# Stage changes re-ordered, and h2 transposed ahead of y in the mixer's chunks

**Profile.** How to read it: one execution, slowest core, us unless ns; L and a number is a source line. 1 busy time by engine, 2 the same in 40 slices (tenths; PEclk the granted TensorE clock), 3 DMA queues, 4 the chain that set the end, 5 groups by cost and what they waited for, 6 DMA issues and landing times. The chain is left out here.

```text
span 2102.3 us, 26900 instructions
## 1 busy us (share of the span) xinstructions
PE 2071.3 (99%) x10031; PEld 1736.4 (83%) x10031; DVE 1441.7 (69%) x1993; ACT 914.2 (43%) x1557; POOL 412.9 (20%) x252
## 2 busy tenths in 40 slices
PE   9999999999999999899999899999999999999998
PEld 8897878879788888688888788888788888888887
DVE  6897999889467777876666866666654535624285
ACT  6632434343444445644555644554331313313163
POOL 0000000000002322332332322332263034400012
PEclk9999999999999999999999999999999999999999
DMA  5121212113556975855446655445766455443376
GB/s 202 31 86 52 63 41 86 46 49 108 181 181 186 269 232 172 265 179 157 138 147 188 228 165 163 140 139 178 256 230 241 170 200 195 165 167 134 140 251 219
DMA packets 254144, 338.55 MB, mean 161 GB/s; under 512 B 11584, under 2 KB 195648, under 8 KB 240192
## 3 DMA queue, kind: packets, MB, share of 16 engines
q1 hardware_dynamic: 221376, 315.80, 45.5%
q10 hardware_dynamic: 32384, 20.98, 3.2%
q0 software_dynamic: 256, 0.07, 0.0%
HBM read 225.58 MB, written 111.21 MB: 160 GB/s over the span
## 5 line engine op out<-in xcount | busy, mean ns | idle before, releaser
L1972 PE MATMUL psum<-x_hi,w_hi_P 128*128 128x512 f32 x896 | 351.2, 392 | 11.2 <-DVE x_lo L1916 8.5
L2190 PE MATMUL psum<-w_hi,hid_hi 128*128 128x512 f32 x896 | 348.7, 389 | 1.8 <-DVE hid_lo L2068 1.8
L1972 PE MATMUL psum<-x_lo,w_hi_P 128*128 128x512 f32 x896 | 350.3, 391 | 0.0
L1972 PE MATMUL psum<-x_hi,w_lo_P 128*128 128x512 f32 x896 | 350.2, 391 | 0.0
L2190 PE MATMUL psum<-w_hi,hid_lo 128*128 128x512 f32 x896 | 348.6, 389 | 0.0
L2190 PE MATMUL psum<-w_lo,hid_hi 128*128 128x512 f32 x896 | 348.6, 389 | 0.0
L2068 DVE TENSOR_TENSOR hid_lo<-hid_raw,hid_hi 128x1024 fp32r<-128x1024 f32 x112 | 176.6, 1613 | 207.0 <-ACT hid_hi L2063 207.0
L2063 ACT ACTIVATE hid_hi<-hid_raw 128x1024 fp32r<-128x1024 f32 x112 | 113.0, 1051 | 343.0 <-DMA hid_raw<-scratch_hid 342.9
L1885 POOL TENSOR_TENSOR w_raw<-w_raw 128x512 f32<-128x512 f32 x128 | 180.0, 1426 | 412.9 <-DVE w_lo_P L1898 367.7
L1898 DVE TENSOR_TENSOR w_lo_P<-w_raw,w_hi_P 128x512 fp32r<-128x512 f32 x224 | 182.6, 827 | 107.6 <-ACT w_hi_P L1894 104.6
L1894 ACT ACTIVATE w_hi_P<-w_raw 128x512 fp32r<-128x512 f32 x224 | 136.7, 628 | 255.8 <-PE psum L1972 250.4
(11 more groups left out here) (284 smaller groups left out, 3812.5 us busy)
## 6 DMA issues: line engine op xcount, KB each, us to landing
scratch_hid<-stage SPq DMA_DIRECT2D x224, 256.0 KB, 3.7
hid_raw<-scratch_hid SPq DMA_DIRECT2D x56, 1024.0 KB, 4.8
w_raw<-in_w SPq DMA_DIRECT2D x52, 1024.0 KB, 5.1
w_grain<-in_w SPq DMA_DIRECT2D x48, 512.0 KB, 5.3
x_raw<-scratch_h2s SPq DMA_DIRECT2D x14, 1024.0 KB, 8.4
w_raw<-in_w_in SPq DMA_DIRECT2D x22, 512.0 KB, 3.6
scratch_h2s<-h2s SPq DMA_DIRECT2D x8, 1280.0 KB, 10.7
scratch_qk<-qout ACTq DMA_DIRECT2D x16, 512.0 KB, 3.3
```

What stands on the lines that cost most here:

```text
L1972: mm = nc.tensor.matmul(psum[:, bank_1(op, g), :], l, r, start=kt == 0 and i == 0, stop=kt == 3 and i == 2)
L2190: mm = nc.tensor.matmul(psum[:, bank, :], l, r, start=f == 0 and k == 0, stop=f == NFP - 1 and k == 2)
```

**Timings so far.**

- median of 3 runs: 2101.05 us (2100.6 to 2102.07)
- the profiled execution: its time, its span: 2104.1 us, 2102.3 us
- TensorE (PE) busy: 2071.3 us, 99% of the span
- VectorE (DVE) busy: 1441.7 us, 69%
- ScalarE (ACT) busy: 914.2 us, 43%
- GpSimd (POOL) busy: 412.9 us, 20%
- TensorE's granted clock, mean: 0.996

**Task.**

```python
h_in = rms_norm(x, pre_mix_norm_w)
proj = h_in @ w_in                      # q, k, v, o, gates, conv value and gate
h = mlstm_chunkwise(q, k, v, i, f)      # 4 heads x 128, 16 chunks of 128 tokens
y_mlstm = sigmoid(o) * head_norm(h) * mlstm_norm_w
y_conv = silu(group_norm(causal_conv31(val * sigmoid(gate))))
y = concat(y_mlstm, y_conv) @ w_out
x = x + rms_norm(y, post_mix_norm_w)
h2 = rms_norm(x, pre_mlp_norm_w)
m = square(relu(h2 @ w_ff1)) @ w_ff2    # 1024 -> 4096 -> 1024
x = x + rms_norm(m, post_mlp_norm_w)
```

**Change tried.** No operation is added or taken away; orders within the engines' programs are changed, and with them a few waits.

- In each chunk TensorE transposes h2 of three chunks back before this chunk's y, no longer after it.
- At the change from phase a to b, the wait for phase a's last stores (`th_out`) and the split of chunk 1's convolution part (`yc_high`, `yc_low`) come after the head roots and the normalising of chunk 1 on ScalarE and VectorE. VectorE waits for the stores right before it writes y of chunk 1.
- At the change from b to c, VectorE makes the low part of P1's tokens after the two `post_scale` of that chunk. GpSimd combines the last pair of h2 after the weights of group 3, no longer ahead of those of group 2, and its sums are stored at group 2, no longer at 0.
- At the change of token halves, ScalarE and VectorE split the tokens of a slot ahead of the weights (and, in slot 3, ahead of ScalarE's `relu_square` and VectorE's `combine`). GpSimd's weights of group 17 wait for the low part of P5's tokens, no longer of P4's.
- In the mixer GpSimd's early combinations of group 0 are spread over every other chunk.

```diff
@@ -1370,10 +1370,11 @@
                     scale_q(pool, c)
                 if c == NCH + 3:
                     prefetch["combine"](pool, 1)
-                if c >= 5 and c % 2 == 1:
+                elif c >= 5 and c % 2 == 1:
                     combine_h2(pool, (c - 5) // 2)
-                if NCH // 2 + 2 <= c < NCH // 2 + 6:
-                    prefetch["combine"](pool, 0, [c - NCH // 2 - 2])
+                if c % 2 == 0 and NCH // 2 + 2 <= c <= NCH:
+                    prefetch["combine"](pool, 0, [(c - NCH // 2 - 2) // 2])
+            late["last_sums"] = lambda pool: combine_h2(pool, NPAIR - 1)
 
         def tensor_parts(pe):
             def scores(c):
@@ -1469,12 +1470,12 @@
                         pe.wait_ge(sem["evac"][e], evacs(N_SLOTS - 1, e))
                 if c + 1 < NCH:
                     scores(c + 1)
-                if c < NCH:
-                    transpose_y(c)
                 if c == NCH + 1:
                     prefetch["start"](pe, OPS[:1])
                 if 3 <= c < NCH + 2:
                     transpose_h2(c - 3)
+                if c < NCH:
+                    transpose_y(c)
                 if 1 <= c <= NCH:
                     project(c - 1, 1)
                 if c == NCH + 1:
@@ -1559,13 +1560,14 @@
 
         def scalar(act):
             do = scalar_parts(act)
-            for k in range(2):
-                act.wait_ge(sem["th_out"][k], 16 * th_stores(N_SLOTS - 1, k))
-            do["yc_high"](1)
             for c in range(1, NCH + 3):
                 if c < NCH:
                     do["denominators"](c)
                     do["head_roots"](c)
+                if c == 1:
+                    for k in range(2):
+                        act.wait_ge(sem["th_out"][k], 16 * th_stores(N_SLOTS - 1, k))
+                    do["yc_high"](1)
                 if c + 1 < NCH:
                     weights(act, c + 1)
                 if c + 1 < NCH:
@@ -1640,6 +1642,9 @@
                 link(nc.vector.tensor_tensor(s_h, rs_h, rden, ALU.mult))
                 if c >= 1:
                     dve.wait_ge(sem["y_t"], c)
+                if c == 1:
+                    for k in range(2):
+                        dve.wait_ge(sem["th_out"][k], 16 * th_stores(N_SLOTS - 1, k))
                 for h in range(H):
                     i = nc.vector.tensor_scalar(y_of(c)[:, h * P:(h + 1) * P], head_ps(2, h)[:, 0:HD],
                                                 aggr[:, 2 * h:2 * h + 1], s_h[:, h:h + 1], ALU.subtract, ALU.mult)
@@ -1707,11 +1712,12 @@
         def vector(dve):
             do = vector_parts(dve)
             prefetch["eps"](dve)
-            do["yc_low"](1)
             for c in range(1, NCH + 3):
                 if c < NCH:
                     do["update_state"](c)
                     do["normalise_heads"](c)
+                if c == 1:
+                    do["yc_low"](1)
                 if c + 1 < NCH:
                     exponents(dve, c + 1)
                 if c == NCH + 1:
@@ -1725,8 +1731,6 @@
                     do["weigh"](c + 1)
                 if c < NCH:
                     do["y_low"](c)
-                if c == NCH - 1:
-                    prefetch["low_x"](dve, "P1")
                 if c == NCH + 1:
                     prefetch["low_x"](dve, "P6")
                     do["sum_squares"](NCH - 1)
@@ -1737,6 +1741,8 @@
                 if 1 <= c <= NCH:
                     do["post_scale"](c - 1, 0)
                     do["post_scale"](c - 1, 1)
+                if c == NCH - 1:
+                    prefetch["low_x"](dve, "P1")
                 if c + 1 < NCH:
                     do["yc_low"](c + 1)
             late["evacuate"] = lambda: do["evacuate_h2"](NCH - 1)
@@ -1875,7 +1881,7 @@
 
         pool.wait_ge(sem["w1_in"], 16 * (g + 1))
         if g == NFP + 1:
-            pool.wait_ge(sem["xs_lo"], x_count("P4", 1, 1))
+            pool.wait_ge(sem["xs_lo"], x_count("P5", 1, 1))
         for i in parts:
             op, a, b = T_1[i]
             if g >= 1:
@@ -2104,7 +2110,7 @@
                 load_x(sp, "P3", 1)
             if g + 2 < NGRP:
                 load_w1(sp, g + 2)
-            if g == 0:
+            if g == 2:
                 late["store_sums"](NPAIR - 1)
             if g == NFP - 1:
                 load_x(sp, OPS[3], 1)
@@ -2157,6 +2163,8 @@
     def gpsimd(pool):
         for g in range(2, NGRP):
             combine_w1(pool, g)
+            if g == 3:
+                late["last_sums"](pool)
         for op in OPS_2[1:]:
             add_grains(pool, op)
         for i in range(0, 2 * NPAIR, 2):
@@ -2219,6 +2227,8 @@
                 nc.scalar.activation(c_1[:], ps1("P1", g), ACT.Copy).then_inc(sem["copy"], 1)
                 if g >= 1:
                     late_squares(g - 1)
+            if (g, s) in x_later:
+                high_x(act, x_later[(g, s)], 1)
             if g + 1 < NGRP:
                 high_w1(act, OPS[s - 1], g + 1)
             if s == 3:
@@ -2233,8 +2243,6 @@
                 relu_square(c_11, "11", "C11", g, quad("P1", g))
             if s == 7:
                 relu_square(c_21, "21", "C21", g, c_21[:])
-            if (g, s) in x_later:
-                high_x(act, x_later[(g, s)], 1)
 
         def late_squares(g):
             relu_square(c_7, "22", "C22", g, quad("P4", g))
@@ -2345,12 +2353,12 @@
                 gather("C22", c_7, c_7, "P5", g)
                 gather("V", c_x, c_x, "P5", g)
                 gather("C12", c_x, c_x, "P3", g)
+            if (g, s) in x_later:
+                low_x(dve, x_later[(g, s)], 1)
             if g + 1 < NGRP:
                 low_w1(dve, OPS[s - 1], g + 1)
             if s == 3 and g >= 1:
                 combine(g - 1)
-            if (g, s) in x_later:
-                low_x(dve, x_later[(g, s)], 1)
 
         def read(n):
```

**After the run.** Run time went down by 0.78%.

The kernel after takes 2085.26 us (median of 4 runs, 2084.46 to 2085.39), beside 2101.56 us for the kernel before on the same chip (4 runs, 2100.6 to 2102.28): 16.3 us less, ratio 0.9922 with a 95% interval from 0.9905 to 0.9939. It is faster, and inside the range that was forecast (2081 to 2093, likeliest 2086.5).

What follows compares the result with a forecast made beforehand. TensorE, busy 99% of the span, bounds the kernel; gains 6.3 + 3 + 2.1 + 1.5 + 4.8 + 1.3 = 19 us, less 2.1, 1.5 and perhaps 1, leave 14 to 15: 2086.5 us, range 2081 to 2093.

Steps and rivals of the forecast that it cites:

- four named waits: TensorE's waits that the moved work feeds: x_lo 8.5 us, y 5.3, c_x 2.1, t_post 1.3, 17.2 together.
- the tokens at the change of halves: P5's tokens come ahead of VectorE's four sums, GpSimd behind; TensorE's 6.3 us wait and about 3 us of clock go.
- What was to be given back there: At the token halves, group 17's gather into c_x comes late: 2.1 us of wait and 1.5 of clock lost.
- GpSimd's h2 sums: Near 891 us, sums slowing VectorE move to a calmer group; 2.1 us c_x wait and 1.5 of clock go.
- The waits for y: 2.7 us at phase a to b goes, h2 transposes fill the rest in chunks, 0.5 given back: 4.8 us.
- The wait for t_post: TensorE's 1.3 us wait for t_post goes with the low part moved behind it.
- new waits: Counted against the gains: perhaps 1 us of new waits.

**Why the prediction was right.**

**The frame.** It said that TensorE, busy 99% of the span, can only win its waits and the slow clock behind them. So it was: no matmul was added or taken away, four named waits went from 17.2 to 3.4 us in all, and the time fell by 16.3 us, from 2101.56 to 2085.26 us.

**The main cause, the tokens at the change of halves.** VectorE made the low part of P5's tokens behind four sums that nobody waited for, and TensorE stood still for 6.3 us. Forecast: this wait goes, with about 3 us of work at 1.2 GHz behind it. With the new order of the tokens and GpSimd's later start alone, the old kernel took 2093.46 us beside 2103.46, 10.0 us less; in its trace, as in that of the whole change, the stretch around this place is 8.3 us shorter, the largest of all. The decisive part is the order on VectorE: P5's tokens ahead of the four sums of the stage buffer. The order alone gave 9.9 us, and the same 8.3 us in the trace. The prediction also named GpSimd as what slowed the sums, without weighing the two. With GpSimd's start alone put off, the sums ran in 0.69 us each where they had taken 1.6 to 1.8, the wait fell from 6.3 to 2.3 us and the time by 5.4 us (6.8 us in the trace). Both causes were real; the order removes all of what the other removes.

**What was to be given back there.** This term was mis-sized. The prediction expected the gathers behind the tokens to be late, and took over the 2.1 us wait for c_x and 1.5 us of slow clock from the earlier place where VectorE is crowded; a wait of 0.7 us came, with the clock at 1.00. At the earlier place GpSimd had eight operations in a row, to 890.3 us, and the six weight splits among VectorE's gathers took 1.2 to 1.5 us each. Here it had four, over at 1183.1 us; the first of the four sums kept its 0.68 us, and of the splits between the sums and the wait only one took 1.2 us, the others 0.68. So the gathers were less late than supposed.

**GpSimd's h2 sums.** Forecast: 2.1 us of wait for c_x and 1.5 us of clock go. With these sums put back ahead of group 2's weights, a wait of 2.11 us was back, the clock fell to 0.66, and the stretch from chunk 15 to group 4 took 4.0 us longer. The cause was right. The size was in part luck, since it was read from one execution: three kernels that differ from before only at the token halves waited 2.0 to 2.2 us for c_x at the same place with the clock at 1.00. From P2's first matmul to group 4 they took 81.9 to 82.1 us, before 84.5 and after 80.5, so about 1.5 us are the wait's and 2.5 the clock's.

**The waits for y.** Forecast 4.8 us: 2.7 at the change from phase a to b, and about 2 from the h2 transposes that fill the others. The trace has chunk 1's y transposed at 603.20 us where it had been 607.22, which is 3.4 us once the earlier start of that execution (0.7) is taken off. In before VectorE stood there behind ScalarE, and ScalarE behind the stores:

```profile
598.76 0.63 ACT L1511 ACTIVATE y_hi<-yc_c 128x512 fp32r<-128x512 f32 x1 [2.44 <-DMA scratch_o<-th]
```

```profile
599.43 0.69 DVE L1615 TENSOR_TENSOR y_lo<-yc_c,y_hi 128x512 fp32r<-128x512 f32 x1 [7.12 <-ACT y_hi L1511]
```

Chunk 1's wait for y was 2.7 to 3.2 us in all four traced kernels with the old order at this place and at most 0.2 us in the four with the new one, but no run changed this part alone. Putting y ahead of h2 again cost 1.5 us between the first and last numerators; the times alone (ratio 0.9926 against 0.9922) cannot tell that apart from nothing. So the part that names the change, h2 ahead of y, is one of its smaller gains.

**The wait for t_post.** Forecast: 1.3 us go, at no cost. This term was mis-sized too. The wait went, but TensorE then came earlier to P2's tokens, which came hardly sooner, and waited 2.2 us there where it had waited 0.8. From chunk 15's last numerators to P2's first matmul the kernel takes 32.4 us where four kernels with the old order took 32.7: of the t_post wait and chunk 15's share of the y waits, some 2 us together, 0.3 us was won. With P1's low part put back alone, t_post's wait came back with 2.1 us, the wait for P2's tokens fell to 0.5 us and the kernel took 1.4 us more in its trace, about what the slow clock behind that wait cost (0.76 over 5 us); by the times (ratio 0.9929 against 0.9922) there is no difference to be told.

The clock of 0.69 behind the new wait cost next to nothing. With y ahead of h2 the same wait of 2.2 us had the clock at 1.00 behind it, and from P2's first matmul to group 4 that kernel took 80.3 us, the kernel after 80.5. At full speed TensorE had three more waits for tokens there (0.6, 0.3 and 0.5 us); at the slower clock they shrank to one of 0.15.

**The sum.** 19 us of gains less 4.6 given back made 14.4; 16.3 came. All terms were read from one execution of before, 2.5 us slower than its median, and against that execution 18.8 us came: 8.3 at the token halves where 5.7 had been left after the 3.6 given back, 5.6 in the chunk loop for 4.8, and 4.2 at the change from b to c for 4.9 less 1 for new waits. About 2.5 of these 4.2 us are the slow clock behind the c_x wait, which the three other traced kernels with the same code there did not have. So the main mechanisms were right, but that the total came within 2 us is partly luck: what was given back at the halves was too much, and the clock at c_x was one execution's. GpSimd's early combinations of group 0, spread over the chunks, were never run alone; what they are worth is open.

**What to carry to other kernels.**

When an engine is busy 99% of the span, list its waits one by one and ask of each what its releaser did just before: here that was work nobody waited for (four sums), done ahead of work that everybody waited for (the last tokens). Reordering such a queue gains the wait and the slow clock that may follow it. Two fixes of one wait do not add, and an engine freed of one wait comes earlier to the next, so count the gain at the next place where it must wait anyhow.

**What the runs showed of the hardware.**

A wait of about 2 us does not always cost the same. At the same place, with the same code around it, TensorE waited 2.15 us for c_x in the kernel before and in the one with only GpSimd's wait changed. The clock in the 5 us around it was 0.70 in before and 1.00 in the other, with 10 instructions against 14:

```profile
890.00:895.00 5.00, 3.08 (x14) 1.00 0.63 180
```

Likewise the new wait for P2's tokens, 2.21 us in the kernel after with the clock at 0.69 behind it, was 2.23 us in the kernel with y first, with the clock at 1.00. At the change from a to b, chunk 1's wait for y was 3.15 us both in the kernel with the token order alone, with the clock at 1.00 from 605 to 610 us, and in the one with the token order and GpSimd's wait, with 0.66:

```profile
605.00:610.00 5.00, 3.57 (x11) 0.66 0.93 298
```

The length of such a wait alone did not decide whether 1.2 GHz followed. The times of whole runs go with their mean clock: of the kernel before's 13 runs on one chip, the seven up to 2103.46 us have a mean granted clock of 0.997, the six above, up to 2107.05, have 0.995 or 0.996. The ten runs with only GpSimd's wait changed go from 2094.3 us at 0.999 to 2102.84 at 0.996. At which waits a run lost its clock is not on record.

Operations of GpSimd and VectorE that each read two SBUF tiles slowed each other, and not always the same way. Beside GpSimd three sums of two SBUF tiles took 1.67 to 1.77 us on VectorE instead of 0.69, while a sum with one PSUM operand kept 0.67 us:

```profile
1181.82 0.67 DVE L2323 TENSOR_TENSOR c_x<-c,psum 128x512 f32<-128x512 f32 x1
```

That line is from the kernel after, beside the last of GpSimd's four operations. But in the kernel with the token order alone, VectorE's two token splits kept their 2.36 us and one GpSimd operation beside them took 5.10 us, where four took 5.68 us in the kernel with only GpSimd's wait changed. The Trainium skill, "SBUF — State Buffer", section "SBUF: two separate sides", says that GpSimd and a VectorE operation with two SBUF inputs share a port pair that one holds for a whole instruction while the other blocks. The trace agrees that each can hold up the other: 5.10 us on GpSimd, 1.7 us on VectorE. GpSimd's operation stood through several VectorE instructions in a row there; what decides which of the two is held up, no run shows.
